# Splitting the expert picks between groups of dots, and moving the first exponential forward

### What is the reference?

```python
q = (xb @ wq).reshape(T, PEER_HEADS, 2, PEER_HALF_DIM)
s = jnp.einsum('thpd,hpkd->thpk', q, keys)
sv, si = lax.top_k(s, 16)                       # keys: 16 of 128, twice
cand = sv[:, :, 0, :, None] + sv[:, :, 1, None, :]
cidx = si[:, :, 0, :, None] * 128 + si[:, :, 1, None, :]
top_s, pos = lax.top_k(cand, 16)                # experts: 16 of 256
eidx = jnp.take_along_axis(cidx, pos, axis=-1)
g = jax.nn.softmax(top_s, axis=-1)
act = jax.nn.gelu(jnp.einsum('thkd,td->thk', u_tab[eidx], xb))
return jnp.einsum('thk,thkd->td', g * act, v_tab[eidx])
```

### What does the change do?

ScalarE runs the exponential of head 0 behind query copy 8 (the ninth); that of head f + 1 now opens step f. On VectorE pick_keys takes one half of the keys at a call, pick_experts is cut into rank_experts and name_experts, and the pieces stand between the four groups of four dots: head f + 1 is ranked and named in step f, the keys of head f + 2 are picked at its end. copy_vidx stands behind eight dots of its step, finish behind all sixteen.

```diff
+    FIRST_EXP = 8
...
                 if c % 2 == 1 and c >= 3:
                     copy_scores(c // 2 - 1)
+                if c == FIRST_EXP:
+                    soft_exp(0)
             copy_scores(NQ // 2 - 1)
-            for f in range(AHEAD):
-                soft_exp(f)
             for f in range(NF_ALL + 3 * PH):
                 i, h = f // PH, f % PH
+                if f + 1 < NF_ALL:
+                    soft_exp(f + 1)
...
                 if f < NF_ALL:
                     gelu_dots(f)
-                if f + AHEAD < NF_ALL:
-                    soft_exp(f + AHEAD)
...
-            for f in range(AHEAD):
-                pick_keys(f)
-                pick_experts(f)
+            for p in range(2):
+                pick_keys(0, p)
+            rank_experts(0)
+            name_experts(0)
+            for p in range(2):
+                pick_keys(1, p)
             for f in range(NF_ALL + 3 * PH):
                 i, h = f // PH, f % PH
                 if f < NF_ALL:
                     dot_batch(f, 0)
+                if f + 1 < NF_ALL:
+                    rank_experts(f + 1)
+                if f < NF_ALL:
+                    dot_batch(f, 1)
                 if 1 <= f <= NF_ALL:
                     weigh(f - 1)
+                if f + 1 < NF_ALL:
+                    name_experts(f + 1)
+                if h == 0 and 1 <= i <= NT:
+                    copy_vidx(i - 1)
+                if f < NF_ALL:
+                    dot_batch(f, 2)
+                if f + AHEAD < NF_ALL:
+                    pick_keys(f + AHEAD, 0)
+                if f < NF_ALL:
+                    dot_batch(f, 3)
+                if f + AHEAD < NF_ALL:
+                    pick_keys(f + AHEAD, 1)
                 if h == 2 and 2 <= i < NT + 2:
                     finish(i - 2)
-                if f < NF_ALL:
-                    dot_batch(f, 1)
-                if f + AHEAD < NF_ALL:
-                    pick_keys(f + AHEAD)
-                if f < NF_ALL:
-                    dot_batch(f, 2)
-                    dot_batch(f, 3)
-                if h == 0 and 1 <= i <= NT:
-                    copy_vidx(i - 1)
-                if f + AHEAD < NF_ALL:
-                    pick_experts(f + AHEAD)
```

More of the change, by code:

```diff
@@ L955, in top16, with pick_keys, rank_experts @@
                 return nc.vector.max_index(idx_out[:, 8:16], val_out[:, 8:16], rep)
[L957 to L966, removed]
+            def pick_keys(f, p):
+                if p == 0:
+                    dve.wait_ge(s_loaded[f % 4], 16 * (f // 4 + 1))
+                last = top16(s_in[f % 4][:, p * NK:(p + 1) * NK], s_rep[:, :], key_val[:, p, :], key_idx[:, p, :])
+                if p == 1:
+                    last.then_inc(keys_picked, 1)
+                dve.drain()
+            def rank_experts(f):
                 nc.vector.tensor_copy(key_idxf[:, :, :], key_idx[:, :, :])
@@ L974, in pick_experts, with name_experts @@
                 dve.drain()
+            def name_experts(f):
+                at = (f // PH % 2) * P + (f % PH) * TOPK
                 TS(top_ab[:, 0, :], top_pos[:, :], 4, None, ALU.logical_shift_right)
```

### Where does the old version spend its time?

The page is one execution under the profiler, slowest core; times in us unless marked ns, Lnnn a source line. Parts: engine busy times, 40 slices in busy tenths (PEclk is TensorE's granted clock), DMA queues, the critical chain, the costliest instruction groups (busy, mean ns, idle before and its releaser), DMA issues.

```text
span 4150.3 us, 27970 instructions
## 1 busy us (share of the span) xinstructions
PE 2856.1 (69%) x7912; PEld 928.9 (22%) x7912; DVE 2251.8 (54%) x5167; ACT 563.9 (14%) x875; POOL 2083.0 (50%) x2070
## 2 busy tenths in 40 slices
PE   6999999999995003665656566666666666575676
PEld 2444444444885000000000000000000000000111
DVE  5435530013103998676767766766767676676400
ACT  3046630001111000000000000100100010000000
POOL 1000000001101556777777777777777777777765
PEclk8999999999998555777777777777777777768899
DMA  6301011122654778999999999999999999999998
GB/s 260 121 31 35 33 36 36 35 103 82 217 171 158 262 279 331 409 407 404 404 405 400 401 408 401 398 409 405 402 399 409 391 409 409 396 403 409 386 379 310
DMA packets 348518, 1218.29 MB, mean 294 GB/s; under 512 B 42039, under 2 KB 58551, under 8 KB 346718
## 3 DMA queue, kind: packets, MB, share of 16 engines
q0 software_dynamic: 294912, 1073.87, 66.3%
q1 hardware_dynamic: 36270, 103.53, 6.9%
q10 hardware_dynamic: 17200, 39.33, 3.2%
HBM read 1195.58 MB, written 21.00 MB: 293 GB/s over the span
## 4 chain that ended last, share of the span: by engine, by line
PE 34%; DMA 25%; POOL 23%; issue 9%; DVE 7%; ACT 1%; DVEq 1%; ACTq 0%; SPq 0%; POOLq 0%
DMA lru<-in_v,vidx 25%; PE bank L1104 16%; POOL lru L492 12%; POOL xs L481 11%; PE bank L1270 5%; PE bank L1307 5%; DVE wgt L1005 4%; PE bank L1237 3%; PE bank L1173 1%; PE bank L1078 1%; PE bank L1280 1%; PE bank L1144 0%; PE bank L1138 0%; DVE cand_rep L985 0%; DVE cand_rep L982 0%
## 5 line engine op out<-in xcount | busy, mean ns | idle before, releaser
L1005 DVE SCALAR_TENSOR_TENSOR wgt<-xs,wgt 128x1024 bf16<-128x1024 f32 x1024 | 1234.0, 1224 | 589.1 <-DMA xs<-in_u,eidx 564.3
L481 POOL DMA_INDIRECT xs<-in_u,eidx x1024 | 1022.0, 998 | 667.7 <-DVE wgt L1005 323.5
L492 POOL DMA_INDIRECT lru<-in_v,vidx x1024 | 1020.6, 997 | 371.7 <-issue 261.1
L1307 PE MATMUL bank<-lru,hT 128*32 128x512 f32 x2048 | 842.7, 881 | 516.3 <-DMA lru<-in_v,vidx 512.7
L1307 PE MATMUL bank<-lru,yT 128*32 128x512 f32 x2048 | 772.9, 826 | 429.3 <-DMA lru<-in_v,vidx 424.6
L1104 PE MATMUL bank<-hT,wgt 128*128 128x512 f32 (+1 forms) x1280 | 529.1, 574 | 10.8 <-ACT lru L634 4.9
L469 POOL TENSOR_TENSOR xs<-xs,wgt 128x1024 f32<-128x1024 f32 x8 | 20.5, 2594 | 875.7 <-DVE wgt L916 875.7
L1307 PEld LDWEIGHTS bank<-lru,hT 128*32 128x32 f32 x2048 | 125.0, 131 | 1228.2 <-DMA lru<-in_v,vidx 1036.8
L1307 PEld LDWEIGHTS bank<-lru,yT 128*32 128x32 f32 x2048 | 120.8, 127 | 1080.2 <-DMA lru<-in_v,vidx 931.7
L1104 PEld LDWEIGHTS bank<-hT,wgt 128*128 128x128 f32 x1280 | 244.1, 191 | 291.5 <-issue 279.3
L684 ACT ACTIVATE gact<-dots 128x16 f32<-128x16 f32 x64 | 13.8, 216 | 1856.1 <-DVE wgt L1005 1856.0
(11 more groups left out here) (188 smaller groups left out, 2104.7 us busy)
## 6 DMA issues: line engine op xcount, KB each, us to landing
hT<-in_wq ACTq DMA_DIRECT2D x59, 512.0 KB, 3.7
ybT<-in_w_mod SPq DMA_DIRECT2D x10, 2048.0 KB, 8.0
wgt<-in_w_in SPq DMA_DIRECT2D x36, 512.0 KB, 4.3
xs<-in_u,eidx POOLq DMA_INDIRECT x1024, 10.3
lru<-in_v,vidx POOLq DMA_INDIRECT x1024, 10.3
key_scores<-hT ACTq DMA_DIRECT2D x32, 256.0 KB, 3.4
wgt<-key_scores SPq DMA_DIRECT2D x64, 128.0 KB, 5.8
hT<-in_w_mod SPq DMA_DIRECT2D x2, 2048.0 KB, 18.5
```

The source lines that it names most:

```text
L481: pool.indirect_dma_start(out=u_slot[s % URING], out_offset=None, in_=t_in["u"], in_offset=bass.IndirectOffsetOnAxis(ap=eidx[:, at:at + 1] ...
L492: pool.indirect_dma_start(out=v_slot[n % VRING], out_offset=None, in_=t_in["v"], in_offset=bass.IndirectOffsetOnAxis(ap=vidx[:, at:at + 1] ...
L1005: STT(dot_junk[k % 2], u_slot[s % URING], 1.0, h2_cur[i % 2], ALU.mult, ALU.mult, accum_out=dots[:, (f % 2) * TOPK + k:(f % 2) * TOPK + k ...
L1307: last = mm(bank[h][32 * j:32 * j + 32, :], w_mask[i % 2][:, j * 1024 + g * 32:j * 1024 + (g + 1) * 32], v_slot[s][:, h * H:(h + 1) * H], ...
```

### How long did it take before?

| | |
|---|---|
| Time, median of 3 runs | 4157.11 us (4153.36 to 4159.9) |
| The profiled execution: its own time, its span | 4152.12 us, 4150.3 us |
| Busy: TensorE, VectorE, GpSimd, ScalarE | 2856.1, 2251.8, 2083.0, 563.9 us |
| Dots (L1005 on VectorE, x1024) | 1224 ns each |
| Gathers of in_u (L481) and of in_v (L492), x1024 each | 998 and 997 ns each to issue, 10.3 us to landing |
| Read from HBM | 1195.58 MB |

### What was expected?

VectorE was taken to bound the kernel up to the first gather of in_v, the gathers from there to the end. 4157 - 29 (earlier start) + 51 (stops at copy_vidx) = 4179 us, range 4148 to 4212.

### Faster or slower?

Change in run time: +5.0%.

The kernel after takes 4368.76 us (4359.48 to 4372.58, four runs) against 4158.24 us before: a ratio of 1.0505, 95% interval 1.0486 to 1.0524. That is 210.5 us slower, where 22 us slower was forecast.

A forecast was written before the change was run, and what follows sets the result against it.

The forecast's parts named there:

- the stops: At copy_vidx, moved behind eight dots, GpSimd idles 13 us in each of six tiles, 5.5 hidden: 45 to 78 us, say 51.
- GpSimd issues one gather after another: From the first gather of in_v to the end, the gathers bound the kernel, with the DMA share at 1.02.
- The earlier start: Before in_v: exponential behind nine query copies gains 22 us, picking one head ahead 7.6 us; together 29 us.
- The forecast of the other side: At copy_vidx, queues refill after each stop, loss per tile under 3 us, about 4140 us; faster given 0.14.

### Why was the prediction wrong?

The direction was right (slower), the size was not: 4179 us forecast, 4368.76 us measured, outside the range of 4148 to 4212. A whole term was missing, and it is the main cause of the outcome. The direction wasn't luck: the stops that were forecast are real, and an estimate without the missing term, from the kernel with picking in two blocks (4127 us) and the 60 to 86 us that the stops cost, is 4187 to 4213 us, still slower than before.

**Main cause: the picking cut into four pieces per head, which makes VectorE's dots hold up GpSimd's gathers.** A gather issued by GpSimd that starts while a dot (a scalar_tensor_tensor on two sources, 1.23 us) runs ends 0.9 us behind the dot's end: 662 of 671 cases in the kernel after. In the kernel before, 75% of the dots start within 0.25 us behind a gather's start and are nearly over when the next gather comes; in the kernel after, with four pieces, it is 28%. So GpSimd spends 1091 and 1121 ns on a gather instead of 998 and 997, and from 2200 to 3000 us it issues 540 gathers instead of 604. With the picking put back into two blocks, all else of the change kept but the place of copy_vidx, the kernel took 4126.9 us; with four pieces and the same place of copy_vidx 4309.1 us: 182 us. With the keys alone split it took 4207.2 us, with ranking and naming alone split 4245.0 us. With each dot replaced by a reduction of the same length over one source, everything else as in the kernel after, a gather took 947 ns and the kernel 4178.2 us, in a single run. In all kept traces VectorE's other instructions with two full sources hold gathers in the same way, and those with one don't, even where they write as much as they read; so it is the second source that holds a gather.

The Trainium skill bears on this in "SBUF — State Buffer", section "Who interferes with whom": a VectorE instruction with two SBUF inputs contends with a GpSimd instruction that reads SBUF, the port pair that the two share is an exclusive lock, the order of issue decides who blocks, and a tensor_reduce on trn2 never contends. The traces agree where VectorE came first: 1.91 us for a gather that started 0.12 us into a dot, 0.94 us for gathers that started in a reduction. Where the gather came first they show hardly any block: a dot that started 0.14 us into a gather took 1.23 us, and no dot of either kernel took more than 1.30 us.

**"GpSimd issues one gather after another", the DMA share 1.02, taken as a bound that smaller pieces can't move.** This is the step that failed. The share of 1.02 was read as "the transfers are the limit", and the split of the picking was priced at nothing. The transfers were a limit, but the kernel before was nearly at two limits at once: a gather took GpSimd 1.00 us on average and some 0.30 us to the next, 1.30 us, while the stretch from 2200 to 3000 us took 800 / 604 = 1.32 us per gather. With no gather held it would be 0.94 + 0.30 = 1.24 us, 0.08 us to spare. Some 0.11 us more per gather were enough to make GpSimd's issue the limit: with four pieces and the stops taken out again (copy_vidx back in its old place) the same stretch took 800 / 564 = 1.42 us per gather, of which 1.11 us in the gather and 0.30 us to the next. The landing time fell from 10.3 to 6.2 us. The signs stood in the trace before: gathers of 1.42 and 1.81 us between many of 0.94, each with a dot running at its start. One of them, in the kernel before:

```profile
2251.22 1.22 DVE L1005 SCALAR_TENSOR_TENSOR wgt<-xs,wgt 128x1024 bf16<-128x1024 f32 x1 [0.98 <-DMA xs<-in_u,eidx]
2251.43 1.81 POOL L492 DMA_INDIRECT lru<-in_v,vidx  x1 [0.30 <-issue]
```

**The stop at copy_vidx (GpSimd idle 13 us in each of six tiles, 5.5 of them hidden by the queue), forecast at 45 to 78 us, say 51.** Right in mechanism, somewhat low in size. GpSimd stood for 69.1 us in six waits of 11.5 us; with copy_vidx alone put back the kernel took 4309.1 us, 59.7 us less. Moved alone into the kernel before, it cost 85.8 us, 14.3 us a tile, with waits of 18.5 us: in the kernel that the forecast was worked out for, the stop is longer than the 13 us and costs more than the whole range.

**The earlier start (the first exponential moved into the query stage), forecast at 29 us.** Right: in_v's first gather starts at 1577.7 us instead of 1604.7, 27 us, and the kernel with picking in two blocks, which keeps the early exponential (in_v from 1573.3 us), was 25.7 us faster than the kernel before.

The sum as measured, from the traces of the two profiled executions: from the first gather of in_v to the last, GpSimd spent 210 us more inside gathers (2095.8 against 1885.8), 67 us more in the six stops (69 less the usual 0.30 us before each gather), and 31 us less in its other waits, above all for TensorE to free slots of in_v. With the start 27 us earlier that is 210 + 67 - 31 - 27 = 219 us, and the two spans, 4368.8 and 4150.3 us, differ by 218.5.

The forecast of the other side (queues that refill, so that a stop costs under 3 us a tile and the start wins) did not come: with the stops alone taken out the kernel gained 10 us a tile.

Not settled is why each further piece takes dots out of step. Shown is only that the share of dots that start just behind a gather falls with the number of pieces: 75 to 76% with two, 39 to 49% with three, 28 to 30% with four. Pieces of another length, or two blocks in other places, weren't tried.

### What carries over to other kernels?

Before you cut one engine's work into finer pieces, look at what its instructions do to an engine beside it: if GpSimd issues gathers at nearly the rate of the transfers (here 1.30 us of 1.32 us), a two-source VectorE instruction that merely starts at another moment can make issue the limit. The sign that told this from slow transfers was a shorter time to landing together with a longer issue. And a wait for the far end of a pipeline belongs as late in the step as it can stand: eight dots earlier, copy_vidx cost 60 to 86 us.

### What did the runs show of the hardware that was not expected?

- An indirect gather on GpSimd takes 0.94 us, or, if it starts during a dot, until 0.9 us after that dot's end, up to 1.99 us; a tensor_reduce of 1218 ns doesn't hold it. A 128 x 1024 tensor_tensor holds it (104 of 104 cases), a MATCH_REPLACE8, which writes as much as it reads, doesn't (0 of 19).
- It depends on who starts first, to within 0.05 us: the gathers that started less than that into a dot took 0.94 us, and the longest dot of either kernel took 1.30 us.
- The two engines fell into step by themselves with two blocks of picking: 75 to 76% of the dots began within 0.25 us behind a gather's start, in three kernels alike.
- With 0.12 us more than 1.00 us for the issue of a gather, the transfers fell from 403 to 360 GB/s in the kernel after, and to 377 GB/s with the stops taken out.
